# Attention of the second block by pairs of heads: scores alternately on two row halves, values as two column strips

## Chip, cores and metric

The kernel is one program on one NeuronCore of a Trainium2 chip. The metric is the device time of one execution, in microseconds (us). The profile is that of one execution, with its own span.

## What is computed

Two blocks follow one another, each of two layers, on 256 tokens of 1024 features. The change touches only the attention of the second block. It has 16 heads of 64 features in three families, and three kinds of scores. Cut to that:

```python
def fox_attention(q, k, v, log_f):            # 4 heads, with a forget gate
    s = q @ k.T * ATTN_SCALE + c_q - c_k       # c = cumsum(log_f)
    p = softmax(s where kpos <= qpos); return p @ v

def dilated_attention(q, k, v):               # 4 heads
    # softmax over three dilated windows, joined by their log sums

def nsa_attention(...):                       # 8 heads in 2 groups, with gates gb
    o_c = p_c @ v_cmp                          # compressed keys and values (15 windows)
    o_s = p_s @ v_sel; o_w = p_w @ v_win       # selected blocks; window
    return gb[..., 0:1] * o_c + gb[..., 1:2] * o_s + gb[..., 2:3] * o_w

# hybrid_mixer: mix = concatenate([o_fox, o_nsa, o_dil]); return mix @ w_out
```

## The kernel before

All activations are kept transposed, features on partitions and the 256 tokens along the free dimension. Large weight products are done in three matmuls per 128 rows: a rounded upper part and a lower part of weights and activations. A weight block of 128x1024 is loaded by SyncE into one of six slots `RING`, rounded by ScalarE (`uppers`, L1127) into `WH` and its remainder formed by GpSimd (`lowers`, L2496) in `RINGL`. `project` (L393) runs the 24 matmuls of a block.

Each engine has its own instruction order, written out by hand as loops over rounds; the engines meet by semaphores. `attention2` exists three times: for TensorE (L1015), ScalarE (L1668) and VectorE (L2364). It runs once in each layer of the second block. Its 24 `UNITS` (L295) are four `fox` heads, four `dil`, eight `win` and eight `sel`; two following units share one tile of Q and K (`QK[:, q, :]`), one on partitions 0 to 63, the other on 64 to 127 (`par`).

A unit passes through these steps, each in a later round i:

- `weigh(i)`: TensorE adds the mask (a matmul of the identity with a bfloat16 mask of 384 columns), for `fox` the forget gate on four rows, and the scores on 64 rows, 128 and 256 columns, all into one bank `w2`. VectorE takes the maxima (L2369) and ScalarE the exponential (L1674) into one of four buffers `PQ`, with the sums.
- `scale(i - 1)`: VectorE divides by the sums (L2375).
- `turn_over(i - 3)`: three transposes (L1037, by L368) into a bank `t2`, copied into `PB` by ScalarE for even units and by VectorE for odd ones.
- `values(i - 4)`: TensorE multiplies by the values. The stationary operand `VX[:, 0, v, :]` has the 128 features of both heads of the pair, so one half of the result's 128 partitions is of use for each unit; the two units write columns 0 to 255 and 256 to 511 of a bank. After the second unit, ScalarE copies the two useful quarters into `MIX` (L1690), or VectorE adds them for `sel` (L2406). `sel` units have one more product on 15 rows, with the compressed values.

Between these steps, in the rounds named in `TILE_AT`, `HIDDEN_AT`, `FOLD_AT` and `MIX_AT`, TensorE does projections of later tiles (`tile2`), their rotation (`rotate2`), the compression (`compress_hidden` with four column strips of 32, `compress_fold`, `compress_out`, `compressed`, `compressed_over`) and parts of the output projection (`mix_rows`).

Banks are handed out in turn by `take` (L343), among `in_turn[0]` banks: 6, from round 10 on 4, from round 14 on 3. TensorE waits in `take` until the last user of that bank has been read. After the loop `mix_rest` (L927) takes bank 7, which `values` used.

## Time and profile before

| | us |
|---|---|
| median of 3 runs (3038.22 to 3042.14) | 3041.12 |
| span of the profiled execution | 3040.4 |
| TensorE busy | 2869.7 |
| `attention2`, first layer (2235.43 to 2372.64) | 137.21 |
| `attention2`, second layer (2651.52 to 2796.73) | 145.21 |

The span is the time from the first to the last instruction of one execution. Busy times of TensorE are modelled for its pipelined matmuls: of two that overlap, the start of the next one less the start of the first tells what the first one costs. A profile row of a matmul names the operands' tiles, so the mask is `PS<-Z`, scores are `PS<-AR 64*128` (64 rows of the array, 128 columns of it), values `PS<-AR 128*128 128x256`, a strip of 32 columns `128*32`. A float32 matmul shows as two instructions.

### The profile page before, as it was taken

The page shows a single profiled execution, that of the slowest core. Times are in us where ns is not written, and L with a number is a line of the kernel's source. Part 1 is how long each engine was busy: PE and PEld are TensorE (multiplying, and loading weights), DVE is VectorE, ACT ScalarE, POOL GpSimd, SP SyncE. Part 2 cuts the span into 40 slices and gives each one's busy share as a digit, 9 for nine tenths or more (in the row PEclk, how much of TensorE's full clock was granted, in tenths as well). Part 3 has the DMA queues.
Part 4 walks back from the last instruction along what each step waited for, and adds up shares of the span by engine and source line. Part 5 has one row for each costly group of instructions (what it writes and reads, how often), then busy time and mean ns, then how long its engine had stood idle before and what let it go on. Part 6 is the DMA issues. An engine that isn't in the chain of part 4 may idle for free.

```text
span 3040.4 us, 45574 instructions
## 1 busy us (share of the span) xinstructions
PE 2869.7 (94%) x19100; PEld 2462.3 (81%) x19100; DVE 1300.0 (43%) x2725; ACT 1323.9 (44%) x2220; POOL 1380.3 (45%) x646
## 2 busy tenths in 40 slices
PE   7999998899999999998999899899998999999998
PEld 5778876688876888877788698899986799877898
DVE  3777767532234111015677653332236341164440
ACT  3254433323424322225454346444554564544563
POOL 3432030244432543435422176578652488532686
PEclk9999999999999999999999999999999999998999
DMA  6332022133324343334211154445443255431454
GB/s 238 117 104 81 28 77 81 45 118 97 118 79 168 118 145 125 116 117 172 91 54 42 42 160 147 125 157 181 151 134 108 91 182 173 130 130 51 133 181 123
DMA packets 103555, 359.50 MB, mean 118 GB/s; under 512 B 11126, under 2 KB 17526, under 8 KB 102840
## 3 DMA queue, kind: packets, MB, share of 16 engines
q1 hardware_dynamic: 103352, 356.60, 36.1%
q8 instruction: 151, 2.47, 0.3%
q14 instruction: 52, 0.43, 0.0%
HBM read 355.51 MB, written 1.05 MB: 117 GB/s over the span
## 4 chain that ended last, share of the span: by engine, by line
PE 83%; DVE 7%; ACT 5%; POOL 3%; issue 1%; DMA 1%; SPq 0%; ACTq 0%; DVEq 0%
PE PS L357 83%; POOL RINGL L2496 2%; ACT AR L1147 1%; DVE AR L1779 1%; ACT WH L1127 1%; PE PS L368 1%; ACT XT L1147 1%; DVE SM L2013 1%; ACT L1147 1%; DVE XT L1779 1%; DVE AR L1783 0%; POOL HTR L2501 0%; DVE AR L1787 0%; DVE AR L1940 0%; DVE AR L2032 0%
## 5 line engine op out<-in xcount | busy, mean ns | idle before, releaser
L2496 POOL TENSOR_TENSOR RINGL<-RING,WH 128x1024 fp32r<-128x1024 f32 (+1 forms) x554 | 1299.1, 2357 | 1549.0 <-ACT WH L1127 1548.3
L357 PE MATMUL PS<-HTR,WH 128*128 128x256 f32 (+2 forms) x2736 | 877.0, 322 | 0.0
L1127 ACT ACTIVATE WH<-RING 128x1024 fp32r<-128x1024 f32 (+1 forms) x554 | 568.6, 1035 | 653.9 <-PE PS L357 524.3
L357 PE MATMUL PS<-HTH,WH 128*128 128x256 f32 (+1 forms) x2336 | 749.4, 322 | 25.5 <-POOL RINGL L2496 21.4
L357 PE MATMUL PS<-HTH,RINGL 128*128 128x256 f32 (+1 forms) x2336 | 727.4, 317 | 4.1 <-POOL RINGL L2496 4.1
L357 PE MATMUL PS<-ARR,WH 128*128 128x256 f32 (+2 forms) x2688 | 693.4, 326 | 18.0 <-ACT WH L1127 5.8
L357 PEld LDWEIGHTS PS<-HTR,WH 128*128 128x128 f32 (+1 forms) x2736 | 524.9, 192 | 40.4 <-issue 2.6
L357 PEld LDWEIGHTS PS<-ARR,WH 128*128 128x128 f32 (+1 forms) x2688 | 468.5, 192 | 65.1 <-issue 15.7
L357 PEld LDWEIGHTS PS<-HTH,WH 128*128 128x128 f32 x2336 | 449.7, 193 | 67.4 <-issue 30.8
L357 PEld LDWEIGHTS PS<-HTH,RINGL 128*128 128x128 f32 x2336 | 445.0, 192 | 33.5 <-POOL RINGL L2496 5.3
L357 PE MATMUL PS<-ARR,RINGL 128*128 128x256 f32 (+1 forms) x1472 | 467.0, 327 | 1.5 <-POOL RINGL L2496 1.5
L1147 ACT ACTIVATE AR<-PS 128x512 f32<-128x512 f32 (+5 forms) x418 | 193.0, 480 | 393.5 <-PE PS L357 387.0
L357 PEld LDWEIGHTS PS<-ARR,RINGL 128*128 128x128 f32 x1472 | 275.8, 189 | 27.6 <-POOL RINGL L2496 1.9
L357 PE MATMUL PS<-AR 128*128 128x256 f32 (+6 forms) x1016 | 246.6, 374 | 25.6 <-DVE AR L2032 16.3
L1779 DVE TENSOR_TENSOR AR<-AR,PS 128x512 f32<-128x512 f32 (+2 forms) x92 | 48.8, 530 | 504.6 <-PE PS L357 476.0
L357 PEld LDWEIGHTS PS<-AR 128*128 128x128 f32 (+3 forms) x1016 | 165.6, 193 | 73.5 <-issue 29.2
L1787 DVE SCALAR_TENSOR_TENSOR AR<-PS,CVW,AR 128x255 f32<-128x255 f32 (+1 forms) x176 | 84.9, 483 | 148.0 <-ACT AR L1147 144.7
L1787 DVE SCALAR_TENSOR_TENSOR XT<-XT,AR 128x512 f32<-128x512 f32 (+1 forms) x32 | 34.0, 1067 | 225.3 <-ACT AR L1147 225.3
L1779 DVE TENSOR_TENSOR AR<-AR 128x256 f32<-128x256 f32 (+1 forms) x158 | 100.5, 655 | 42.1 <-ACT AR L1147 40.3
L1147 ACT ACTIVATE MG<-PS 128x448 f32<-128x448 f32 (+2 forms) x128 | 69.4, 546 | 106.4 <-PE PS L357 105.7
L1787 DVE SCALAR_TENSOR_TENSOR PS<-Z,CVW,PS 128x482 f32<-128x482 f32 (+9 forms) x150 | 110.8, 738 | 4.9
L357 PE MATMUL PS<-AR,CM 128*32 128x64 f32 (+5 forms) x1500 | 92.8, 270 | 15.0 <-ACT AR L1147 11.0
(195 smaller groups left out, 3407.8 us busy)
## 6 DMA issues: line engine op xcount, KB each, us to landing
RING<-w_ada_in SPq DMA_DIRECT2D x96, 512.0 KB, 3.6
RING<-w_up_in SPq DMA_DIRECT2D x88, 512.0 KB, 4.2
RING<-w_gates_in SPq DMA_DIRECT2D x48, 512.0 KB, 3.5
RING<-w_ff_gate_in SPq DMA_DIRECT2D x44, 512.0 KB, 4.2
RING<-w_ff_up_in SPq DMA_DIRECT2D x44, 512.0 KB, 3.7
RING<-w_glu_in SPq DMA_DIRECT2D x32, 512.0 KB, 4.3
RING<-w_ff_down_in SPq DMA_DIRECT2D x32, 512.0 KB, 3.5
RING<-w_in_in SPq DMA_DIRECT2D x32, 512.0 KB, 3.6
```

The costliest lines, as they stand in the source:

```text
L357: return e.matmul(out_, lhsT, rhs, start=start, stop=stop)
L368: return e.transpose(out_, in_, IDENT[0:n, 0:n])
L1127: e.activation(RINGS[name][:, j, 0:width], RING[:, b % NSLOT, 0:width], ACT.Copy).then_inc(*a_upper.up(b))
L1147: return e.activation(out_, in_, f, bias=bias, scale=scale)
L1779: return e.tensor_tensor(out_, a, b, op)
L1787: return e.scalar_tensor_tensor(out=out_, in0=a, scalar=s, in1=b, op0=op0, op1=op1)
L2013: e.tensor_reduce(MXC[:, c], ps("score", l, who, u)[:, 0:n], AXX, ALU.max).then_inc(*d_att.up("rmax", l, who, u))
L2496: e.tensor_tensor(RINGL[:, i, 0:width], RING[:, i, 0:width], RINGS[name][:, j, 0:width], ALU.subtract).then_inc(*g_lower.up(b))
```

## The change

TensorE's `weigh` runs in even rounds only and does two units: both masks, both gates, then the scores alternately on partitions 0 to 63 and 64 to 127, into two banks. `values` runs in odd rounds for both units of a pair. Its stationary operand is cut to the 64 features of each unit, and the result is written to partitions 0 to 63 and 64 to 127 of one bank, columns 0 to 255. So one copy (or addition) of 128x256 takes the place of two of 64x256. In `sel` units the product with the compressed values is issued ahead of the wait for `PB`. ScalarE and VectorE do `weigh` for two units in even rounds, and VectorE does `scale` for two in odd rounds. `PQ` has six buffers rather than four. The bank counter starts anew at rounds 10 and 14, ahead of `weigh`.

```diff
-        PQ = [AR[:, 13824 + 384 * i:14208 + 384 * i] for i in range(4)]
+        PQ = [AR[:, a:a + 384] for a in (13824, 14208, 14592, 14976, 18944, 19328)]
...
+                    both = [(u + par, slice(64 * par, 64 * par + 64),
+                             take("w2", l, u + par, until=(a_mix, "exp", l, u + par))) for par in range(2)]
...
+                    for _, _, o in both:
+                        mm(o[:, 0:384], IDB, DQ if kind == "dil" else MQ, True, False)
                     if kind == "fox":
                         pe.wait_ge(*a_mix.to("ct8", l))
+                        for n, _, o in both:
+                            one = IDENT[0:4, n:n + 1].to_broadcast([4, P])
+                            mm(o[:, 0:128], one, CT8[:, 0:128], False, False)
+                            mm(o[:, 128:384], one, CT8[:, 0:256], False, False)
+                    for _, r, o in both:
+                        mm(o[:, 0:128], QK[r, q, 0:128], QK[r, k, 0:128], False, False)
+                    for n, r, o in both:
+                        mm(o[:, 128:384], QK[r, q, 128:256], QK[r, k, 0:256], False, True).then_inc(
+                            *p_mix.up("score", l, n))
...
                 def values(u):
-                    if par == 0:
-                        bank(mix_bank(u), "mix", l, u, until=(d_mix if kind == "sel" else a_mix, "mix", l, u + 1))
-                    o = banks[mix_bank(u)][:, 256 * par:256 * par + 256]
-                    pe.wait_ge(*(d_mix if u % 2 else a_mix).to("pb", l, u))
+                    bank(mix_bank(u), "mix", l, u, until=(d_mix if kind == "sel" else a_mix, "mix", l, u + 1))
+                    halves = [slice(64 * par, 64 * par + 64) for par in range(2)]
+                    o = banks[mix_bank(u)]
                     if kind == "sel":
                         pe.wait_ge(*a_mix.to("pct", l, 3))
-                        mm(o, VC, PCT[:, 2 * (o_ - 2) + par, :], True, False)
-                    mm(o, VX[:, 0, v, :], pt[:, 0:256], first, False)
-                    mm(o[:, 128:256], VX[:, 1, v, :], pt[:, 256:384], False, last).then_inc(*p_mix.up("value", l, u))
+                        for par, c in enumerate(halves):
+                            mm(o[c, 0:256], VC[:, c], PCT[:, 2 * (o_ - 2) + par, :], True, False)
+                    pe.wait_ge(*a_mix.to("pb", l, u))
+                    pe.wait_ge(*d_mix.to("pb", l, u + 1))
+                    for par, c in enumerate(halves):
+                        mm(o[c, 0:256], VX[:, 0, v, c], PB[(u + par) % 4][:, 0:256], first, False)
+                    for par, c in enumerate(halves):
+                        mm(o[c, 128:256], VX[:, 1, v, c], PB[(u + par) % 4][:, 256:384], False, last).then_inc(
+                            *p_mix.up("value", l, u + par))
...
                 for i in range(ROUNDS2):
-                    if i < 24:
+                    if i in (10, 14):
+                        turn[0], in_turn[0] = 0, {10: 4, 14: 3}[i]
+                    if i < 24 and i % 2 == 0:
                         weigh(i)
...
-                    if 0 <= i - 4 < 24:
-                        values(i - 4)
+                    if 0 <= i - 4 < 24 and i % 2:
+                        values(i - 5)
...
-                        copy(MIX[0:64, o_, :], b[0:64, 0:256])
-                        copy(MIX[64:128, o_, :], b[64:128, 256:512]).then_inc(*a_mix.up("mix", l, u))
+                        copy(MIX[:, o_, :], b[:, 0:256]).then_inc(*a_mix.up("mix", l, u))
...
-                        tt(MIX[0:64, o_, :], MIX[0:64, o_, :], b[0:64, 0:256], ALU.add)
-                        tt(MIX[64:128, o_, :], MIX[64:128, o_, :], b[64:128, 256:512], ALU.add).then_inc(
-                            *d_mix.up("mix", l, u))
+                        tt(MIX[:, o_, :], MIX[:, o_, :], b[:, 0:256], ALU.add).then_inc(*d_mix.up("mix", l, u))
...
-                    if i < 24:
+                    if i < 24 and i % 2 == 0:
                         weigh(i)
-                    if 0 <= i - 1 < 24:
+                        weigh(i + 1)
+                    if i < 24 and i % 2:
                         scale(i - 1)
+                        scale(i)
```

## Rows read from the trace of the kernel before

**Rows 1.** The page, parts 1 (busy us, share, instructions) and 4 (the chain)
```profile
PE 2869.7 (94%) x19100; PEld 2462.3 (81%) x19100; DVE 1300.0 (43%) x2725; ACT 1323.9 (44%) x2220; POOL 1380.3 (45%) x646
...
PE 83%; DVE 7%; ACT 5%; POOL 3%; issue 1%; DMA 1%; SPq 0%; ACTq 0%; DVEq 0%
```

**Rows 2.** Windows by rounds: both layers; stretch, length, busy per engine, clock, DMA
```profile
2235.43:2304.17 68.74, 67.25 (x478) 56.57 (x476) 47.59 (x143) 32.24 (x87) 24.53 (x11) 1.00 0.35 113
2304.17:2325.82 21.65, 17.82 (x129) 13.61 (x126) 10.56 (x34) 15.40 (x37) 7.03 (x3) 0.92 0.50 180
2325.82:2334.88 9.06, 9.06 (x69) 7.77 (x66) 6.63 (x31) 2.43 (x10) 0.00 (x0) 1.00 0.01 2
2334.88:2345.60 10.72, 8.07 (x43) 5.31 (x40) 5.41 (x15) 5.43 (x17) 2.34 (x1) 0.84 0.14 49
2345.60:2363.28 17.68, 17.68 (x106) 13.12 (x104) 9.23 (x36) 8.57 (x28) 4.22 (x2) 1.00 0.12 39
2363.28:2372.64 9.36, 7.19 (x36) 4.70 (x34) 5.26 (x14) 1.34 (x4) 0.48 (x1) 1.00 0.10 40
...
2651.52:2726.64 75.12, 71.69 (x478) 59.51 (x476) 47.76 (x143) 32.24 (x87) 24.52 (x11) 0.93 0.30 102
2726.64:2748.46 21.82, 19.25 (x129) 15.11 (x126) 10.58 (x34) 15.39 (x37) 7.03 (x3) 0.84 0.51 181
...
2784.30:2796.73 12.43, 10.57 (x35) 6.69 (x33) 5.25 (x14) 1.34 (x4) 0.48 (x1) 0.65 0.08 32
```

**Rows 3.** TensorE's timeline, rounds 11 and 12: start, busy, line, operation, tiles
```profile
2302.13 1.07 PE L357 MATMUL PS<-RING,AR 128*32 128x256 f32 x16
2303.13 0.55 PE L368 MATMUL PS<-CM,AR 128*128 128x128 f32 x3
2303.51 0.82 PE L357 MATMUL PS<-AR 128*128 128x256 f32 x4
2304.17 0.33 PE L357 MATMUL PS<-Z 128*128 128x384 bf16 x1
2304.42 0.92 PE L357 MATMUL PS<-AR 64*128 64x128 f32 x4
2305.27 0.70 PE L357 MATMUL PS<-AR,CM 128*128 128x256 f32 x2
```

**Rows 4.** TensorE's timeline: the forget gate of one head
```profile
2240.62 0.92 PE L357 MATMUL PS<-AR,CM 4*128 4x128 f32 x4
```

**Rows 5.** TensorE's timeline, round 16: two masks of 128 columns, and what follows
```profile
2326.93 0.29 PE L357 MATMUL PS<-Z 128*128 128x128 bf16 x2
2327.05 1.92 PE L357 MATMUL PS<-AR 128*128 128x32 f32 x16
```

**Rows 6.** TensorE's timeline, round 20: values of a sel head, and the next mask
```profile
2350.09 1.54 PE L357 MATMUL PS<-AR 15*128 15x256 f32 x6
2351.47 0.33 PE L357 MATMUL PS<-Z 128*128 128x384 bf16 x1
```

**Rows 7.** TensorE's timeline: waits, idle time and its end in brackets
```profile
2295.49 1.07 PE L357 MATMUL PS<-RING,AR 128*32 128x256 f32 x16 [1.49 <-DVE AR L1779]
...
2339.85 1.80 PE L368 MATMUL PS<-CM,AR 128*15 128x128 f32 x11 [2.40 <-ACT AR L1674]
...
2372.64 0.39 PE L357 MATMUL PS<-ZR,WH 128*128 128x256 f32 x1 [0.94 <-DVE AR L1779]
```

**Rows 8.** Timelines of VectorE and GpSimd: stopped rotation, GpSimd's block, two additions
```profile
2266.36 2.58 DVE L1779 TENSOR_TENSOR AR<-AR 128x256 f32<-128x256 f32 x1
...
2266.30 2.36 POOL L2496 TENSOR_TENSOR RINGL<-RING,WH 128x1024 fp32r<-128x1024 f32 x1 [3.13 <-ACT WH L1127]
...
2354.64 0.85 DVE L1779 TENSOR_TENSOR AR<-AR,PS 64x256 f32<-64x256 f32 x2 [0.28 <-PE PS L357]
```

**Rows 9.** The chain in order of time, round 15: maxima of VectorE, exponential of ScalarE
```profile
2322.95 0.63 DVE SM L2369 x2
...
2323.81 0.92 ACT AR L1674 x4
```

More of the change, by code:

```diff
@@ L2375, in scale @@
                     kind, par, q, k, v, o, br, _ = UNITS[u]
-                    pq = PQ[u % 4]
+                    pq = PQ[u % 6]
                     dve.wait_ge(*a_mix.to("exp", l, u))
@@ L2416, in attention2 @@
                 for i in range(ROUNDS2 + 1):
-                    if i < 24:
+                    if i < 24 and i % 2 == 0:
                         weigh(i)
-                    if 0 <= i - 1 < 24:
+                        weigh(i + 1)
+                    if i < 24 and i % 2:
                         scale(i - 1)
+                        scale(i)
                     if i - 1 in TILE_AT and TILE_AT[i - 1] in ROTATED:
```

26 lines of the change are left out of this document (6 added, 20 removed).

## Prediction

> **What bounds the kernel now.** I read the page first. TensorE is busy for 94% of the span, and 83% of the chain that ended last are its matmuls [rows 1]. VectorE, ScalarE and GpSimd are each busy for less than half. So the end moves only if TensorE's own sequence gets shorter or waits less. The change touches one stage, `attention2`, which runs once in each of the two layers of the second block. I cut it into stretches at the matmul that adds the mask of a head (`PS<-Z`, 384 columns), since each round of the loop begins with it [rows 2]. The first layer's stage lasts 137.2 us (the six stretches added), and in it TensorE is busy for 127.1. The remaining 10 us are named waits, a few of which are shown [rows 7]. The second layer runs the same instructions; its stretches differ where the granted clock was lower: rounds 0 to 11 took 75.12 us at 0.93 against 68.74 at 1.00, and the tail 12.43 at 0.65 against 9.36 at 1.00 [rows 2].
>
> **The price of the pieces**, as differences of starts within one round [rows 3]. The two matmuls of the values of one head (four instructions, 768 columns) take 2304.17 - 2303.51 = 0.66 us. The two matmuls of its scores have the same columns, on 64 rows of the array, and take 2305.27 - 2304.42 = 0.85, so 0.2 is for going into and out of that shape. The mask takes 0.25 when scores follow. Without a change of shape, two masks of 128 columns take 0.12 [rows 5], so 384 columns 0.18. The Trainium skill, page "TensorEngine Tiling (Array Packing)", section Key Properties, says that a change of the tiling mode drains TensorE; the trace agrees (0.66 against 0.85), and the rule speaks against the new strips of the values.
>
> What strips gain is shown by the compression's matmuls on four column strips of 32: 16 instructions of 256 columns in 3.13 - 2.13 = 1.00 us [rows 3]. A single one costs 0.66 x 256/768 = 0.22, so one after the other they were 3.5 us; they run four at a time, in 0.88 plus 0.12 for the shape.
>
> **Scores.** Before, a pair of heads costs 2 x (0.25 + 0.85) = 2.20 us. After, the masks cost 0.18 + 0.25, and the eight instructions lie alternately on rows 0 to 63 and 64 to 127, into two banks. No row shows two row halves at once. The bounds are full overlap, 0.85 for both, and none, 0.85 + 0.66 = 1.51. I take full overlap, because the strips, the nearest case, do overlap. So 1.28 a pair: 0.92 saved, by 12 pairs 11.0 us a layer; without overlap 0.26 a pair, 3.1. The forget gate on four rows (0.92 busy, like the scores [rows 4]) keeps all its work for both heads and saves one change of shape in each of two pairs, 0.4.
>
> **Values.** Before, 2 x 0.66 = 1.32 a pair. After, two strips of 64 columns of the array at once: 0.66, plus 0.12 to 0.35 for the change into the strip shape and back; I take 0.9, saving 0.4 in each of 8 pairs, 3.3. Without overlap it would be 1.32 + 0.25, 0.25 worse. The `sel` heads have a further 256 columns on 15 rows; one costs 2351.47 - 2350.09 = 1.38 [rows 6], a pair 2.76. After: 0.44 + 0.66 + 0.4 for two changes of shape = 1.5; 1.26 saved in each of 4 pairs, 5.0. TensorE's work thus shrinks by 11.0 + 0.4 + 3.3 + 5.0 = 19.7 us a layer.
>
> **Evictions.** Two copies of 64x256 by ScalarE become one, and two additions of VectorE (0.85 together [rows 8]) one of about 0.43. Only the latter lies on the path, at the end, where bank 7 is waited for.
>
> **What the new order makes wait.** A softmax takes, from the end of the scores, 2323.81 - 2322.95 = 0.86 on VectorE, then 0.92 on ScalarE [rows 9]. For a pair the second exponential ends 1.28 + 0.86 + 2 x 0.92 = 4.0 us or a little less after the round's start. Stretch by stretch:
>
> Rounds 0 to 11. TensorE's own saving up to the first compression matmul (6 score pairs, of which the second head of the last stood later before; 2 gates; 3 value pairs) is about 6 us. It arrives earlier, but VectorE must have made `XW`: TensorE waited 1.49 for it [rows 7], behind a VectorE that is without pause since round 5, in part because one 0.42 us addition lasted 2.58 while GpSimd ran a 2.36 us one started at 2266.30 [rows 8]. In that order VectorE's two rounds cost 7.4 of work and up to 2 x 2.2 of such stops, against 9.8 of TensorE after the change: it may or may not keep up. I take 5 of the 6. Rounds 10 and 11: scores of head 11 and the value pairs give 1.5, and the waits of `t2` (bank 0) and `rot2` (bank 1) for the exponentials 10 and 11, behind the late VectorE, take 1.2. Sum: 68.74 - 5.3.
>
> Rounds 12 to 15 (21.65). Two score pairs save 1.8, two value pairs 0.8; the reset of the bank counter takes the head of bank 3 away from the first `mix_rows`, and of the 3.8 us in which TensorE idles there (21.65 - 17.82 busy) I take most to go, 2.9, with 1.0 of the cost of the half clock; but `take` for head 15 now waits for the copy of `t2` 10 on ScalarE, behind two exponentials, a table load and a weight copy: 1.5 by their durations. So 1.8 + 0.8 + 2.9 + 1.0 - 1.5 = 5.0 off.
>
> Rounds 16 and 17 (9.06): the values of heads 12 and 13 wait for the copy of 13, which VectorE does after the whole `compressed` chain; 1.3 of the 1.3 saved is given back. 0.
>
> Rounds 18 and 19 (10.72, with 2.0 of it from the clock of 0.84 by the price below). Before, the third `pct` waited 2.40 for an exponential [rows 7]. After, exponential 19 is done at about 4.0, the last two `pct`, `t2` 15 and 16 and the values end at 6.7 to 7.7: 3.0 off in the first layer, 1.5 in the second.
>
> Rounds 20 to 23 (17.68, no idle): two score pairs 1.84, two `sel` pairs 2.5: 4.4 off.
>
> Rounds 24 to 27 (9.36): three transposes 1.1, two value pairs 3.0, two waits for the addition 0.45 each: 5.0, so 4.4 off.
>
> Sum: 5.3 + 5 + 0 + 3.0 + 4.4 + 4.4 = 22.1 and 20.6 in the second layer, 42.7. It exceeds 19.7 a layer because waits go too. For stops of VectorE that fall elsewhere I give back about 2.5. Against the profiled run: 3040.4 - 40.2 = 3000.2; the median of the three runs, 3041.1, is 0.7 above that span, so about 3000.
>
> The queues that the moved steps pass: ScalarE's `weigh(i + 1)` now stands ahead of `tile2(i)`'s copy and of the next weight's rounding. It delays them by up to 1.8 us; GpSimd idles over 2 us between its blocks there (24.53 busy of 68.74 [rows 2]), so they are hidden; if not, 1 us a pair. No DMA is moved; SyncE waits for the same blocks.
>
> **The rivals.** (1) *The row halves don't overlap*, the strips do. For: no row shows it. Against: the strips. Scores save 0.26 a pair rather than 0.92: 7.9 a layer, of which some 2 lie in waits: 3012.
> (2) *VectorE and the softmax chain become the bound.* The first stretch gains nothing (10.6), and two stops of 2.2 in each layer fall onto TensorE's waits: 3000 + 10.6 + 8.8 = 3019. For: no pause in VectorE before `XW`. Against: its 47.59 of 68.74 in that stretch.
> (3) *Nothing overlaps*, so the change doesn't do what it says. Scores save 3.1, gates 0.4, `sel` pairs 2.76 - 2.6 = 0.2 each, 0.6; the 8 other value pairs lose 2.0, the new bank waits 2 more: 3040. The Trainium skill, page "TensorE: Matmul & The Clock Gate", section The mechanism (packing small matmuls), says that weight loads overlap running matmuls only where the row group differs, and that matmuls start in the order of the program; two column strips share their row group, and by that rule the values would gain nothing. The trace speaks against it: the 16 strip matmuls took 1.00 us.
> (4) *Slower, by the clock.* The shorter work leaves TensorE less filled, and the granted clock falls through both stages. Price: 75.12 - 68.74 = 6.4 us for 0.07 less over 75 us, that is 1.2 us for each us and unit of clock. Both stages last 240 us after the change; from a mean of 0.94 to 0.70 this costs 0.24 x 240 x 1.2 = 69, so 3069. It decides from a mean of about 0.79 down. For: the tail at 0.65 in one layer. Against: the stretches with most idle time in the first layer stand at 0.92 (3.8 of 21.65) and 1.00 (2.2 of 9.36) [rows 2].
>
> **How the numbers follow.** Chances: forecast 0.62, (1) 0.13, (2) 0.12, (3) 0.05, (4) 0.08. About 0.2%, 6 us, is what a measurement of this kernel can tell from no change. Faster is the forecast, (1) and (2): 0.87; same is (3); slower is (4). The low end has the clock at 1.00 in both stages: at that price the stretches under 1.00 cost (0.08 x 21.65 + 0.16 x 10.72 + 0.07 x 75.12 + 0.16 x 21.82 + 0.35 x 12.43) x 1.2 = 20 [rows 2], of which 3 are counted above; most of the rest, 14, gives 2986. The high end is (2) with 5 for overlap that is only partial: 3024. The two ends leave out (3), (4) and a few in a hundred on either side.
>
> **What would show it.** The scores of a pair, eight instructions on 64 rows, in 0.85 us from first to next start (1.5: rival 1). The value pair, eight instructions on 64 columns, in 0.7 to 1.0, a `sel` pair in 1.5. Rounds 20 to 23 without idle time in about 13.3, the tail in 5. TensorE's wait ahead of the first compression matmul between 0 and 3 us. A mean clock of each stage at 0.9 or more. I am wrong if the idle time of TensorE in a stage grows from 10 us to over 20, or if the clock is under 0.8.

## The result, and the profile after

| | us |
|---|---|
| changed kernel, median of 4 runs (3023.75 to 3030.83) | 3026.89 |
| kernel before, median of the 4 runs beside it | 3039.72 |
| ratio, with its 95% interval | 0.9954 [0.9943, 0.9966] |
| span of the profiled execution | 3021.9 |
| forecast (range) | 3000.0 (2986 to 3024) |

The change is faster by 12.8 us, a third of the 40 that I forecast, and the time lies outside the range. The page of the changed kernel, parts 1 and 4, answers [rows 1]:

```profile
PE 2827.2 (94%) x19100; PEld 2426.8 (80%) x19100; DVE 1323.3 (44%) x2717; ACT 1314.7 (44%) x2204; POOL 1382.4 (46%) x646
...
PE 78%; DVE 11%; ACT 7%; POOL 3%; issue 1%; DMA 1%; SPq 0%; DVEq 0%; ACTq 0%
```

TensorE works 42.5 us less (forecast 2 x 19.7), but the span shrank by 18.5 only. By stages it is 17.7 us in the first (127.07 to 109.33) and 24.2 in the second (134.72 to 110.55), where the mean clock also rose, from 0.91 to 0.95. In the chain TensorE fell from 83% to 78% and VectorE rose from 7% to 11%. VectorE's busy time rose by 23 us although it has fewer instructions. That is the first thing to explain.

The windows by rounds answer [rows 2]; stretch, length, then the busy time of TensorE, its weight loads, VectorE, ScalarE and GpSimd, and the clock:

```profile
2234.78:2305.46 70.68, 62.23 (x478) 51.94 (x476) 56.74 (x147) 30.22 (x84) 25.16 (x11) 0.98 0.35 108
2305.46:2322.91 17.45, 13.95 (x128) 9.59 (x127) 10.49 (x34) 12.82 (x33) 3.90 (x2) 1.00 0.65 228
2322.91:2334.78 11.87, 8.53 (x67) 6.84 (x67) 9.58 (x32) 5.33 (x14) 5.46 (x3) 0.94 0.14 46
2334.78:2342.65 7.87, 6.18 (x43) 3.37 (x41) 3.03 (x13) 4.47 (x14) 0.00 (x0) 0.87 0.00 0
2342.65:2355.38 12.73, 12.73 (x107) 9.69 (x105) 9.03 (x31) 6.37 (x21) 2.35 (x1) 1.00 0.16 51
2355.38:2364.25 8.87, 5.71 (x35) 2.68 (x34) 6.20 (x13) 1.75 (x6) 2.49 (x1) 0.80 0.13 46
...
2651.02:2721.70 70.68, 62.30 (x477) 52.00 (x475) 56.75 (x147) 30.22 (x84) 25.17 (x11) 0.98 0.36 110
```

| stretch, first layer | before | forecast | after |
|---|---|---|---|
| rounds 0 to 11 | 68.74 | 63.4 | 70.68 |
| 12 to 15 | 21.65 | 16.7 | 17.45 |
| 16, 17 | 9.06 | 9.1 | 11.87 |
| 18, 19 | 10.72 | 7.7 | 7.87 |
| 20 to 23 | 17.68 | 13.3 | 12.73 |
| tail | 9.36 | 5.0 | 8.87 |
| sum | 137.21 | 115.1 | 129.47 |

Three stretches came as forecast, three did not: the long first one (7.3 us off), rounds 16 and 17 (2.8) and the tail (3.9). In the first, VectorE's busy time went from 47.59 to 56.74, and TensorE, which had been idle for 1.5 us, was idle for 8.5. The second layer's stage takes 129.29, 15.9 less than before.

**Where the 18.5 us lie.** The first stage gives 7.7, the second 15.9, what lies ahead of the first 0.7 and behind the second 2.1; the stretch between the two takes 7.9 back. It has the same instructions in both kernels. Windows between the stages, and two cuts in them, of the changed kernel:

```profile
2364.25:2651.02 286.77, 272.37 (x2270) 259.81 (x2271) 79.84 (x190) 151.62 (x252) 201.68 (x100) 0.95 0.47 147
...
2574.00:2595.00 21.00, 19.43 (x174) 18.49 (x174) 1.00 (x3) 8.07 (x14) 11.15 (x6) 1.00 0.49 146
2595.00:2617.00 22.00, 17.16 (x120) 14.00 (x121) 9.23 (x25) 7.55 (x19) 5.09 (x6) 0.53 0.00 1
```

and of the kernel before:

```profile
2372.64:2651.52 278.88, 265.91 (x2270) 253.86 (x2270) 79.82 (x190) 151.80 (x252) 201.65 (x100) 0.99 0.47 151
...
2595.00:2617.00 22.00, 18.64 (x198) 15.59 (x196) 10.14 (x26) 10.25 (x23) 7.55 (x8) 1.00 0.24 74
```

The changed kernel gets a mean of 0.53 over 22 us here, so 1.2 instead of 2.4 GHz for most of them, after 21 us at full clock with TensorE busy for 19.43. The kernel before had much of its half clock in the second stage, in several places (rounds 0 to 11 at 0.93, 12 to 15 at 0.84, the tail at 0.65), and took 8.0 us longer there than in the first [rows 2]. Now the second stage has a mean of 0.95 rather than 0.91, and the stretch ahead of it 0.95 rather than 0.99. So much of the 15.9 is clock, and the gain of a stage at like clocks is nearer 7.7. That the one loss is the price of the other is not shown.

**The prices.** TensorE's timeline of the changed kernel: masks, scores and what follows; values of a pair and what follows; a `sel` pair and what follows; gates of both heads and what follows.

```profile
2342.65 0.50 PE L357 MATMUL PS<-Z 128*128 128x384 bf16 x2
2343.08 0.93 PE L357 MATMUL PS<-AR 64*128 64x128 f32 x8
2343.93 0.38 PE L357 MATMUL PS<-ZR,WH 128*128 128x256 f32 x1
...
2276.49 0.87 PE L357 MATMUL PS<-AR 128*64 128x256 f32 x8
2277.29 0.50 PE L357 MATMUL PS<-Z 128*128 128x384 bf16 x2
...
2347.65 1.45 PE L357 MATMUL PS<-AR 15*64 15x256 f32 x12
2349.03 0.50 PE L357 MATMUL PS<-Z 128*128 128x384 bf16 x2
...
2245.36 1.57 PE L357 MATMUL PS<-AR,CM 4*128 4x128 f32 x8
2246.86 0.93 PE L357 MATMUL PS<-AR 64*128 64x128 f32 x8
```

The scores of two heads take 0.85 us, what one took before [rows 3]; the masks 0.43, the values of a pair 0.80 (forecast 0.9), a `sel` pair 1.38 (1.5), the gates 1.50. Both overlaps are whole. Rivals 1 and 3 fall here.

**The waits.** TensorE's timeline, with the idle time and its end in brackets, answers [rows 7]:

```profile
2241.52 0.70 PE L357 MATMUL PS<-AR,CM 128*128 128x256 f32 x2 [0.82 <-ACT AR L1155]
...
2272.70 0.67 PE L357 MATMUL PS<-AR,CM 128*128 128x256 f32 x2 [1.12 <-ACT AR L1155]
...
2284.86 0.67 PE L357 MATMUL PS<-AR,CM 128*128 128x256 f32 x2 [2.83 <-ACT AR L1155]
...
2333.32 1.52 PE L357 MATMUL PS<-AR 128*64 128x256 f32 x8 [2.53 <-DVE AR L2407]
...
2359.07 1.45 PE L357 MATMUL PS<-AR 15*64 15x256 f32 x12 [2.58 <-DVE AR L1787]
```

The first three are the rotation of odd rounds, which waits for ScalarE's raw copy of the tile. Before, the scores of an odd head stood between the tile and its rotation and hid that copy. The wait of 1.49 ahead of the first compression matmul [rows 7] is gone. The other two are for VectorE: the copy of `t2` 13, and the addition that frees bank 7.

**VectorE and GpSimd.** Their timelines, and below them those of rounds 16 and 23:

```profile
2272.89 2.13 DVE L1787 TENSOR_TENSOR ARR<-AR,ZR 128x256 fp32r<-128x256 f32 x1 [0.71 <-ACT ZR L1155]
2274.94 2.47 DVE L2388 SCALAR_TENSOR_TENSOR AR<-AR,Z 128x128 f32<-128x128 f32 x1
...
2272.35 4.90 POOL L2504 TENSOR_TENSOR RINGL<-RING,WH 128x1024 fp32r<-128x1024 f32 x2 [7.05 <-ACT WH L1135]
...
2329.86 2.50 DVE L1787 TENSOR_TENSOR SM<-SM,AR 128x2 f32<-128x2 f32 x8
2355.99 2.11 DVE L1787 TENSOR_TENSOR SM<-SM,AR 128x2 f32<-128x2 f32 x1
...
2329.48 2.36 POOL L2504 TENSOR_TENSOR RINGL<-RING,WH 128x1024 fp32r<-128x1024 f32 x1 [3.47 <-ACT WH L1135]
2355.59 2.49 POOL L2504 TENSOR_TENSOR RINGL<-RING,WH 128x1024 fp32r<-128x1024 f32 x1 [5.61 <-ACT WH L1135]
```

Two blocks of GpSimd run in a row, and each stops one instruction of VectorE until it ends: 0.3 to 0.4 us of work last 2.1 to 2.5. Even an instruction on 2 columns (0.16 us elsewhere) lasts 2.11; it stands ahead of the addition for bank 7, and that is the tail's wait. I count instructions of VectorE of 1.7 us and more, without the row of eight window additions, which takes 2.2 unstopped. The first stage had 7, of which 5 in rounds 0 to 11; it now has 13 and 9. Six more stops of about 2 us are more than the rise of VectorE's busy time in the stage (84.7 to 95.1). The Trainium skill, page "SBUF — State Buffer", section Who interferes with whom, says that VectorE's two-port modes and its instructions with two inputs in SBUF share a port pair with GpSimd, one blocking the other for a whole instruction. The trace agrees: the stopped ones read SBUF (128x2 and 128x256 elements alike), and the maxima, which read the accumulators, keep their 0.31 us each.

Two theories came out of this. **S**: VectorE is late because GpSimd's blocks stop it more often. **O**: the new order is what costs, since the rotation waits for ScalarE's copy and the roundings come in pairs.

### The profile page after: what moved, and what is told of

It is laid out like the page before. It is cut to its first block, busy times and chain, and to the rows that moved or that the text cites. A ratio compares the mean times of both kernels' runs of the same rounds, so it can differ in the third digit from the quotient of the medians.

```text
span 3021.9 us, 45542 instructions
## 1 busy us (share of the span) xinstructions
PE 2827.2 (94%) x19100; PEld 2426.8 (80%) x19100; DVE 1323.3 (44%) x2717; ACT 1314.7 (44%) x2204; POOL 1382.4 (46%) x646
## 4 chain that ended last, share of the span: by engine, by line
PE 78%; DVE 11%; ACT 7%; POOL 3%; issue 1%; DMA 1%; SPq 0%; DVEq 0%; ACTq 0%
PE PS L357 78%; POOL RINGL L2504 2%; DVE AR L1787 2%; ACT AR L1155 2%; ACT WH L1135 1%; ACT AR L1682 1%; DVE AR L1791 1%; ACT L1155 1%; DVE PS L1795 1%; DVE SM L1787 1%; ACT XT L1155 1%; DVE SM L2021 1%; DVE XT L1787 1%; DVE AR L2388 1%; DVE HT L1787 1%
## 5 line engine op out<-in xcount | busy, mean ns | idle before, releaser
L357 PEld LDWEIGHTS PS<-ARR,WH 128*128 128x128 f32 (+1 forms) x2688 | 466.7, 191 | 63.8 <-issue 15.9
L1155 ACT ACTIVATE AR<-PS 128x512 f32<-128x512 f32 (+7 forms) x402 | 187.1, 484 | 420.9 <-PE PS L357 414.5
L1787 DVE TENSOR_TENSOR AR<-AR,PS 128x256 f32<-128x256 f32 (+1 forms) x84 | 45.4, 541 | 492.4 <-PE PS L357 454.3
L357 PE MATMUL PS<-AR 128*128 128x256 f32 (+9 forms) x1016 | 199.5, 379 | 36.7 <-DVE AR L2040 16.3
L357 PEld LDWEIGHTS PS<-AR 128*128 128x128 f32 (+4 forms) x1016 | 127.7, 181 | 80.1 <-issue 20.5
L1787 DVE TENSOR_TENSOR AR<-AR 128x256 f32<-128x256 f32 (+1 forms) x158 | 94.0, 614 | 42.1 <-ACT AR L1155 40.2
```

The source lines that it names most:

```text
L357: return e.matmul(out_, lhsT, rhs, start=start, stop=stop)
L1155: return e.activation(out_, in_, f, bias=bias, scale=scale)
L1787: return e.tensor_tensor(out_, a, b, op)
```

## The experiments

"Stage" is the first layer's `attention2`, with its rounds 0 to 11 in front. Ratios are to the kernel before, run beside each.

| | median us (runs) | ratio [95%] | rounds 0 to 11 | stage |
|---|---|---|---|---|
| before | 3039.72 (4) | 1 | 68.74 | 137.21 |
| after | 3026.89 (4) | 0.9954 [0.9943, 0.9966] | 70.68 | 129.47 |
| e1_before_short | 3017.97 (4) | 0.9930 [0.9914, 0.9947] | 67.18 | 131.58 |
| e2_after_short | 3001.29 (4) | 0.9875 [0.9860, 0.9890] | 63.62 | 118.32 |
| e3_late_rotation | 3021.06 (4) | 0.9941 [0.9927, 0.9956] | 69.93 | 129.83 |
| e4_copy_first | 3025.30 (4) | 0.9954 [0.9939, 0.9969] | 74.07 | 132.67 |
| e5_before_pairs | 3039.10 (10) | 0.9999 [0.9988, 1.0010] | 71.53 | 140.61 |
| e6_scores_only | 3037.61 (10) | 0.9986 [0.9976, 0.9995] | 70.44 | 135.16 |
| e7_values_only | 3032.03 (6) | 0.9967 [0.9952, 0.9981] | 71.04 | 136.61 |
| e8_not_alternate | 3022.48 (4) | 0.9944 [0.9923, 0.9964] | 70.73 | 129.38 |
| e9_scale_scalar | 3030.54 (7) | 0.9971 [0.9960, 0.9982] | 67.15 | 133.17 |
| e10_scale_late | 3030.97 (11) | 0.9975 [0.9966, 0.9984] | 66.91 | 133.50 |
| e11_scale_late_tail | 3043.46 (12) | 1.0014 [1.0004, 1.0024] | 66.90 | 137.91 |
| e12_scale_part | 3013.03 (5) | 0.9906 [0.9891, 0.9921] | 67.19 | 123.89 |
| e13_scale_part_late | 3012.61 (4) | 0.9905 [0.9891, 0.9918] | 66.88 | 123.33 |
| e14_windows_early | 3018.09 (5) | 0.9920 [0.9907, 0.9934] | 69.80 | 128.88 |
| e15_before_scale | 3035.86 (11) | 0.9980 [0.9971, 0.9989] | 67.71 | 137.27 |
| e16_round_early | 3035.75 (11) | 0.9983 [0.9974, 0.9992] | 75.25 | 135.08 |
| e17_round_early_scale | 3024.82 (5) | 0.9936 [0.9923, 0.9950] | 72.34 | 129.86 |

**GpSimd's blocks shortened, in both kernels** (e1, e2). The remainder of these blocks is formed for 256 of 1024 columns only. TensorE issues all its matmuls, with columns that it reads again (an edit not shown here), so the lower parts of these products are left out:

```diff
+                    if b in ({stage_block["w_in2", d, t] for d in range(DEPTH) for t in TILE_AT.values()}
+                             | {stage_block["w_mix_k", d, n] for d in range(DEPTH) for n in range(4)}):
+                        width = 256
                     e.tensor_tensor(RINGL[:, i, 0:width], RING[:, i, 0:width], RINGS[name][:, j, 0:width],
                                     ALU.subtract).then_inc(*g_lower.up(b))
```

> The kernel before, with GpSimd's remainder formed for 256 of 1024 columns only in the blocks of w_in2 (the 12 tiles of the rounds) and w_mix_k; TensorE reads those columns again, so the lower parts of these products are wrong. Every instruction of TensorE stays. Theory S (stops: VectorE stands still while GpSimd works on a block, and the change made these stops more costly): the additions of 2.6 us in rounds 5 to 9 fall to under 1 us, but TensorE loses only its one wait for XW: rounds 0 to 11 from 68.7 to about 67.3. Theory O (order: TensorE's rotation at the start of an odd round waits for ScalarE's copy, whatever GpSimd does): the same here.

> The changed kernel with the same shortened remainder (lower parts wrong). Theory S: VectorE's busy time in rounds 0 to 11 falls from 56.7 to under 45, TensorE's waits there from 8.4 to under 3: 70.7 goes to about 64.5, and against the kernel before with short blocks the change gains 3 us or more in this stretch. Theory O: the waits for the copy of the raw tile at the start of rounds 1, 3 and 5 (0.82, 0.56, 0.24) and most of those in rounds 7 and 9 (1.12, 2.83) stay: 69 or more.

Windows of rounds 0 to 11, first of e1:

```profile
2232.78:2299.96 67.18, 67.18 (x477) 56.56 (x476) 39.98 (x143) 32.33 (x87) 7.40 (x10) 1.00 0.36 114
```

and of e2:

```profile
2233.18:2296.80 63.62, 60.40 (x477) 50.51 (x476) 41.25 (x147) 30.30 (x84) 7.32 (x10) 1.00 0.38 122
```

The stops are gone from both in these rounds, and VectorE's busy time falls by 15.5 us in the changed kernel, by 7.6 in the one before. The changed kernel gains 25.6 us by it, the other 21.8. Between the two the change brings 16.7 us rather than 12.8, and 13.3 in the first stage rather than 7.7. The direction is that of S. A good part of the 21.8 is a gain of the kernel before too, and these kernels do less work.

The other stretches of e2 (rounds 12 to 15, 16 and 17, 18 and 19, 20 to the end) tell more:

```profile
2296.80:2312.63 15.83, 13.74 (x129) 9.58 (x127) 9.26 (x34) 12.83 (x33) 2.07 (x3) 1.00 0.70 245
2312.63:2321.82 9.19, 7.74 (x66) 6.54 (x67) 6.54 (x29) 5.33 (x14) 0.84 (x2) 1.00 0.17 58
2321.82:2328.76 6.94, 5.26 (x42) 2.95 (x41) 3.61 (x16) 4.47 (x14) 0.00 (x0) 1.00 0.00 1
2328.76:2351.50 22.74, 19.59 (x140) 12.84 (x138) 15.22 (x44) 8.12 (x26) 4.84 (x2) 0.87 0.14 47
```

With the rounds 0 to 11 in front these are 63.62, 15.83, 9.19, 6.94 and 22.74 us, where the forecast had 63.4, 16.7, 9.1, 7.7 and 18.3. So with the short blocks every stretch but the last comes as forecast or up to 0.9 us below, and in the last two stops are left, by blocks that this edit doesn't shorten; the wait for bank 7 is still 2.58 us. Of the waits for the raw copy in rounds 1 to 9, 2.4 us are left of 5.6: that is O's part, and the rest came from the stops as well.

**The order on TensorE and ScalarE** (e3, e4, e8):

The first is e3 (TensorE, odd rounds), the second e4 (ScalarE), the third e8 (TensorE).

```diff
+                    late = i % 2 == 1 and i in TILE_AT
+                    if late:
+                        tile2(l, TILE_AT[i], h)
                     if i - 1 in TILE_AT and TILE_AT[i - 1] in ROTATED:
                         rotate2(l, TILE_AT[i - 1])
-                    if i in TILE_AT:
+                    if i in TILE_AT and not late:
                         tile2(l, TILE_AT[i], h)
...
-                product("w_in2", l, i)
+                if i in FIRST_TILES:
+                    ahead("w_in2", l, i)
+                act.wait_ge(*p_block.to("w_in2", l, i))
                 copy(QK[:, i, :], ps("w_in2", l, i)[:, 0:256]).then_inc(*a_mix.up("raw", l, i))
+                if i not in FIRST_TILES:
+                    ahead("w_in2", l, i)
...
-                    for _, r, o in both:
+                    for n, r, o in both:
                         mm(o[:, 0:128], QK[r, q, 0:128], QK[r, k, 0:128], False, False)
-                    for n, r, o in both:
                         mm(o[:, 128:384], QK[r, q, 128:256], QK[r, k, 0:256], False, True).then_inc(
```

> The changed kernel, with TensorE's rotation in odd rounds issued behind that round's tile instead of ahead of it. Nothing else is changed. Theory O: the waits for the raw copy (5.6 us in rounds 1 to 9, 0.6 in round 11) go: 70.7 goes to 65 to 66 in rounds 0 to 11. Theory S: VectorE stays stopped by GpSimd's pairs of blocks, XW and the rotated tiles come as late as before, and the wait moves: 69 to 71.

> The changed kernel, with ScalarE's copy of the raw tile ahead of the rounding of the next weight block in the 12 tiles of the rounds, not behind it. GpSimd's blocks, which follow the roundings, are then 4 to 5 us apart rather than in pairs. Theory S: fewer stops of VectorE fall on its long stretches; VectorE busy 57 to about 50, rounds 0 to 11 at 65 to 67. Theory O: the copy comes 1.05 us earlier in even rounds: waits of 0.82, 0.56, 0.24 and 1.12 go, 2.83 falls to 1.8: about 67. The two differ in VectorE's busy time, not in the sum.

> The changed kernel with the two heads' scores one after the other (128 and 256 columns of the first head, then of the second) instead of alternately; the pairs stay. If an idle row half takes its next matmul as soon as that is queued, the order plays no part: 0.85 us for the eight instructions, as in the changed kernel. If matmuls start strictly in the order of the program, the second head starts behind the first one's last start: some 1.2 to 1.3 us, and 12 x 0.4 us a layer lost where TensorE bounds (rounds 20 to 23: 12.7 to 13.5).

e3 takes the waits for ScalarE away: rounds 0 to 7 go from 42.51 to 38.03 us with TensorE busy throughout, which is all of its own saving. Then TensorE stands still once, ahead of the masks of heads 10 and 11:

```profile
2268.45:2300.35 31.90, 23.94 (x184) 18.69 (x183) 25.66 (x77) 9.29 (x30) 7.65 (x4) 0.89 0.31 108
...
2286.09 0.80 PE L357 MATMUL PS<-Z 128*128 128x384 bf16 x2 [5.42 <-DVE AR L1790]
```

Rounds 8 to 11 take 31.90 us where they took 28.17. So O is right for where TensorE waits in rounds 0 to 7 and wrong for what the time is: VectorE, which is busy for 25.66 of these 31.90, has to deliver the rotated tile of round 8 before head 10, whoever waited earlier. e4 is a miss. It puts 1.7 us between the two blocks; the first stage still has 12 stops (13), and the wait for the raw copy in round 9 is 3.09 us. In the changed kernel it is thus no gain to take the blocks apart; e5 below asks the same the other way round. e8 keeps the price (0.87 us from the first score matmul to the next group) and the time: the alternation plays no part, the halves overlap in either order.

```profile
2252.86 0.93 PE L357 MATMUL PS<-AR 64*128 64x128 f32 x8
2253.73 0.70 PE L357 MATMUL PS<-AR,CM 128*128 128x256 f32 x2
```

In e8's program the 256 columns of the first head stand ahead of the second head's 128. TensorE's groups of instructions between 2252.90 and 2253.18 us of its trace show four score instructions of 128 columns, which are those of both heads, and none yet of 256:

```profile
L357 PE MATMUL PS<-AR 64*128 64x128 f32 x4 | 0.5, 322 | 0.0
```

So the second head's matmul did not wait for those that stand ahead of it in the program.

**Parts of the change alone** (e5: the kernel before with ScalarE's roundings two at a time in odd rounds; e6: the change with the old `values`; e7: the kernel before with only the new `values`). The first edit is e5's, the second what e6 takes back of the change, beside the body of `values` and its evictions, and what e7 alone puts in.

```diff
+            EVEN_TILES = {t for n, t in TILE_AT.items() if n % 2 == 0}
...
-                product("w_in2", l, i)
+                if i not in EVEN_TILES:
+                    ahead("w_in2", l, i)
+                act.wait_ge(*p_block.to("w_in2", l, i))
...
-                    if 0 <= i - 4 < 24:
-                        values(i - 4)
+                    if 0 <= i - 4 < 24 and i % 2:
+                        values(i - 5)
```

> The kernel before, in which ScalarE rounds the weight blocks of the 12 tiles two at a time, in odd rounds, so that GpSimd's blocks follow one another in pairs as in the changed kernel. TensorE's and VectorE's orders are as before. Theory S (the stops of VectorE by GpSimd's pairs are what the change pays): rounds 0 to 11 in the first layer from 68.7 to 70 or more, the wait for XW from 1.5 to 3 or more. Theory O (TensorE's and ScalarE's new order is what it pays): within 0.5 of 68.7.

> The changed kernel with the values as before: one head at a time, 128 columns of the array, two evictions. The pairs of scores, exponentials and scalings stay. Both theories: the loss sits in this part. Rounds 0 to 11 at 70 to 71.5 as in the changed kernel, though its values cost 0.5 a pair more; rounds 20 to 23 at 17.7 - 1.8 = 15.9.

> The kernel before with only the values by pairs, as two column strips and one eviction; masks, scores, exponentials and scalings as before, four buffers PQ. Both theories: nothing of the loss. Rounds 0 to 11 at 67.5 to 68.5, rounds 20 to 23 at 17.7 - 2.7 = 15.0, the tail at 5 to 6 instead of 9.4; the whole 14 to 18 us under the kernel before, which is as much as the whole change brings.

e5 changes nothing in the time, but its rounds 0 to 11 take 71.53 us against 68.74, with VectorE busy for 52.18 rather than 47.59 and a wait of 2.80 us for `XW` rather than 1.49, at a clock of 0.98. That is what S expected of this stretch. So blocks in pairs do cost VectorE time, even in the kernel before; e4 only shows that taking them apart again doesn't give it back in the changed one. By the ratios the scores alone bring 0.0014, the values alone 0.0033, and the whole 0.0046, so the two add up: 4, 10 and 14 us. e7's time misses the 14 to 18 us expected. The scores save TensorE 11 us in each layer, most of the work saved, and bring the least, for two reasons. What they save lies in the rounds in which VectorE is late (rounds 0 to 11 take 70.44 in e6), and the stretch between the stages, with its interval of half clock, takes 288.1 us in e6 against 278.9 before and 279.0 in e7. The values save in the tail: rounds 20 to the end take 23.27 in e7, 27.04 before (29.12 in e6, at a clock of 0.83). Rounds 0 to 11 of e7 are 2.5 us above what I expected, partly by a clock of 0.88 in rounds 8 to 11; the rest is not explained.

**VectorE relieved, with nothing left out** (e9 to e13):

VectorE's `scale` loses its last lines and ScalarE gets a `scale` of its own, behind `tile2` in odd rounds:

```diff
-                    dve.wait_ge(*d_mix.to("rec", l, u))
-                    for qt, w in HALVES:
-                        t = ts(pq[:, w], pq[:, w], RC[:, u, qt:qt + 1], None, ALU.mult)
-                    t.then_inc(*d_mix.up("weighed", l, u))
...
+                def scale(u):
+                    act.wait_ge(*d_mix.to("rec", l, u))
+                    for qt, w in HALVES:
+                        t = copy(PQ[u % 6][:, w], PQ[u % 6][:, w], scale=RC[:, u, qt:qt + 1])
+                    t.then_inc(*a_mix.up("weighed", l, u))
...
+                    if i < 24 and i % 2:
+                        scale(i - 1)
+                        scale(i)
```

e10, e11 and e13 have e3's order too. In e11 VectorE's `values(i - 4)` stands ahead of its `scale` in rounds 21 and 23. e12 and e13 make the move only where `not 12 <= u < 20`.

> The changed kernel with the multiplication of the weights by the reciprocal (two instructions of a head, 0.55 us, 24 heads of a layer) moved from VectorE to ScalarE, behind the raw copy in odd rounds. Nothing is left out. Theory S (VectorE loses its time to GpSimd's blocks, so it is the engine that is late): VectorE's busy time in a stage falls by 13 us and more, as fewer of its instructions can be stopped, from 95 to about 81; rounds 0 to 11 fall from 70.7 to 67 to 69 us, the end of the stage by 1 us; time 3014 to 3020, ratio to before about 0.992. Theory O (the rotation of odd rounds waits for ScalarE's copy, whatever VectorE does): VectorE's load plays no part and ScalarE has more to do, rounds 0 to 11 stay at 70.7 or rise, time 3026 to 3032.

> As e9, and TensorE issues the rotation of odd rounds behind the tile's products, as in e3. Theory S: rounds 0 to 7 stay at 38.0 us as in e3 (TensorE busy throughout), and what e3 then lost in the wait for the windows (5.42 us) shrinks by the 1.1 us that VectorE saves in each of the five pairs of rounds ahead of it and a stop or two, to 0 to 2 us; rounds 0 to 11 come to 65 to 67 us against 69.9 of e3; time 3008 to 3015, ratio about 0.990. Theory O: the windows are late for another reason (the order in which TensorE feeds the last tiles), the wait stays over 4 us and the time at 3018 to 3023.

> As e10, and in rounds 21 and 23 VectorE does the addition of the values ahead of the two reciprocals and their products with the gates, which in the changed kernel stood ahead of it and of which one was stopped for 2.1 us by GpSimd's block. Theory S: TensorE's wait of 2.6 us for bank 7 in the last rounds goes to under 1, rounds 20 to the end come to about 20 us against 21.6 to 22.9; time 2 to 4 us under e10. If instead the stop falls on the addition itself or on the next copy, the wait stays, and the time equals that of e10 within 1 us.

> As e9, but ScalarE does the multiplication only for the heads of the first half (u under 12) and the last four (u from 20), where e9's stages were shorter; for heads 12 to 19 VectorE does it as in the changed kernel. Theory S, with e9's loss put down to ScalarE's own queue in rounds 12 to 19 (the compression's copies stood behind the weights there, TensorE waited 5.53 us): rounds 0 to 11 67.2 us as in e9, rounds 12 to 15 17.5 and 16 to 19 18.3 to 19.7 as in the changed kernel, rounds 20 to the end 19.5 as in e9; a layer 123 to 124.5 us against 129.4, time 3013 to 3018. Rival: the sum of VectorE's and ScalarE's work sets the time and what one gives the other loses; then the layer stays at 129 to 131 us and the time at 3024 to 3030.

> As e12, and TensorE issues the rotation of odd rounds behind the tile's products, as in e3 and e10. Rounds 0 to 7 38.0 us, 0 to 11 66.9 as in e10, rounds 12 to 15 19.1 as in e3, 20 to the end 19.5: time 3010 to 3016. If the wait for the windows alone sets rounds 0 to 11 (4.2 to 4.7 us in e10), this brings nothing over e12 there, and e12 and e13 differ by under 3 us.

In e9 and e10 rounds 0 to 11 came as S said (67.15 and 66.91), and the time did not: rounds 12 to 15 rose from 17.45 to 26.12 us. ScalarE's own queue was late there. Its multiplication waits 2.70 us for VectorE's reciprocal and its gate, with copies for TensorE queued behind it, and TensorE stands for 5.53:

```profile
2315.47 1.49 ACT L1155 ACTIVATE AR<-AR,SM 128x128 f32<-128x128 f32 x4 [2.70 <-DVE SM L1796]
...
2317.66 0.82 PE L357 MATMUL PS<-Z 128*128 128x384 bf16 x2 [5.53 <-ACT AR L1155]
```

e11 is a miss: instead of taking the tail's wait away it makes rounds 20 to the end 4.4 us longer in each layer (23.90 against 19.49), because the reciprocals, now behind the addition, hold up ScalarE's multiplication. In e12 VectorE keeps the heads 12 to 19. Its last stretch and the sum of its first stage:

```profile
2345.51:2365.01 19.50, 16.97 (x140) 11.99 (x138) 12.45 (x35) 10.92 (x34) 4.71 (x2) 1.00 0.17 55
sum 123.89, PE 106.05 PEld 82.29 DVE 84.72 ACT 71.75 POOL 39.43; mean PE 15.15 PEld 11.76 DVE 12.10 ACT 10.25 POOL 5.63
```

That is the 123 to 124.5 expected (the second stage takes 126.41, at a mean clock of 0.95 against 0.99), in 3013.03 us, 26 to 29 less than the kernel before and 14 less than the change alone. Rounds 20 to the end take 19.50 against 21.60 in the changed kernel and 27.04 before. e13 adds e3's order and brings 0.4 us more, within the noise: where TensorE waits makes next to no difference here.

**The control** (e15: e12's move in the kernel before) **and the place of the windows** (e14, on e13).

```diff
-        WINDOWS_AT, COMPRESS_AT, SCORES_AT, TURNED_AT = 9, 15, 16, 18
+        WINDOWS_AT, COMPRESS_AT, SCORES_AT, TURNED_AT = 8, 15, 16, 18
```

> The kernel before with the same move of the multiplication to ScalarE (u under 12 and from 20). Theory S: VectorE was no bound in most rounds of the kernel before (TensorE busy 43.3 of 43.3 us in rounds 0 to 7), so relieving it brings 0 to 4 us, time 3035 to 3040, ratio over 0.998. If the move is a gain of its own, whatever the change, it is worth here as much as in e12, 8 to 12 us, time 3028 to 3032, and then it is no evidence on the change.

> As e13, and VectorE builds the compression's windows in round 8 instead of round 9. If VectorE's order puts the windows late (theory S: it has some 46 us of work in the 53 us ahead of them, so each instruction ahead counts): TensorE's wait there goes from 4.2 to 4.7 us to 0 to 1.5, what is pushed back is the copies and weights of one pair; rounds 0 to 11 come to 63 to 65 us, time 3003 to 3010. If it only swaps one wait for another (the copies of the weights late instead): rounds 0 to 11 65.5 to 67.5 and the time within 2 us of e13.

e15 leaves the first stage at 137.27 us (137.21 before), though VectorE's busy time in it fell from 84.7 to 69.1 and the stops from 7 to 3. Its time is 6 us lower, more than the 0 to 4 that I expected: 4.8 lie in the second layer (140.44 against 145.21, in part the clock) and 3.0 ahead of the first stage. What lies ahead of the first stage takes between 2230.4 and 2241.1 us in these runs, so differences of a few us in the whole time are less sure than those of a stage. With the same relief in both, the change brings 3035.86 - 3013.03 = 22.8 us and 13.4 in the first stage. This is the cleanest evidence that VectorE is what the changed kernel waits for: the whole computation is kept, VectorE's load alone is moved, and that is worth 2 parts in a thousand before and 5 after. It doesn't weigh the stops by themselves, since the first stage still has 11 of 13; their part is told by e1 and e2. And 13.4 is not yet the 22.1 of the forecast.

e14 is a miss, and it shows that I had misread a wait. I took the stand of 4 to 5 us in e3, e10 and e13 for the compression's windows. It is for the scores of heads 10 and 11. In e3 their tile comes last, which VectorE rotates in round 9, the last of its work; in e10 and e13 (4.67 and 4.68 us) a copy of ScalarE comes last, about half a us behind that tile. Building the windows a round earlier only laid them in the path of two blocks of GpSimd (the row of eight additions takes 6.02 rather than 2.2), with a copy of `t2` queued behind:

```profile
2284.06 6.02 DVE L1799 TENSOR_TENSOR AR<-AR,Z 128x120 f32<-128x120 f32 x8
...
2290.59 1.55 PE L357 MATMUL PS<-AR 128*64 128x256 f32 x8 [5.69 <-DVE AR L2421]
```

**Where the blocks lie** (e16, and e17 with e12's move): ScalarE's rounding of an odd round done at the start of the next even round, ahead of the exponentials.

```diff
-                product("w_in2", l, i)
+                if i not in ODD_TILES:
+                    ahead("w_in2", l, i)
+                act.wait_ge(*p_block.to("w_in2", l, i))
...
+                    if i % 2 == 0 and i - 1 in TILE_AT:
+                        ahead("w_in2", l, TILE_AT[i - 1])
                     if i < 24 and i % 2 == 0:
                         weigh(i)
```

> The changed kernel with one order of ScalarE's changed: the rounding that it did at the start of an odd round is done at the start of the next even round, ahead of the exponentials, while ScalarE waits for the maxima; nothing is left out. Each pair of rounds has then one block of GpSimd's beside VectorE's maxima (read from the accumulators) and one behind the exponentials, instead of two in a row beside VectorE's scaling and rotation. If it is where the blocks lie (placement): the stops of VectorE of 1.7 us and more fall from 14 to 9 or fewer in the first layer's stage, rounds 0 to 11 fall from 70.7 to 66 to 68 us, time 3014 to 3020. If it is only how much of them there is (amount: the two engines' work for their common memory port is the same, VectorE has work almost all the time): 12 to 14 stops, rounds 0 to 11 at 69.5 to 72, time 3023 to 3030.

> As e16, with the multiplication of heads 0 to 11 and 20 to 23 on ScalarE as in e12 (67.2 us in rounds 0 to 11, time 3013.0). Placement: rounds 0 to 11 at 63.5 to 65.5 us, time 3004 to 3010. Amount: within 1 us of e12 a stage, time 3011 to 3016. If ScalarE becomes the late engine by the rounding ahead of its exponentials, rounds 0 to 11 rise over 68.

Both are worse than expected by the readings of placement and of amount. The first stage of e16 has 12 stops by the count above, one fewer than the 13 of the changed kernel, and rounds 0 to 11 rise to 75.25 us. A block now falls between the maxima of the two heads of a pair, on the instruction that scales two columns of maxima for the exponentials:

```profile
2256.44 2.11 DVE L1797 TENSOR_SCALAR SM<-SM 128x2 f32<-128x2 f32 x1
2258.47 0.61 DVE L2383 TENSOR_REDUCE SM<-PS 128x1 f32<-128x128 f32 x2
...
2258.59 0.37 ACT L1686 ACTIVATE AR<-PS,SM 128x128 f32<-128x128 f32 x1 [2.54 <-DVE SM L1797]
```

I had looked at the maxima, which aren't stopped, and not at the small instruction between them, which is. In e17 rounds 0 to 11 take 72.34 us, over the 68 that I expected if ScalarE became the late engine. It isn't late by its own queue: in four of these six pairs of rounds it stands idle ahead of its exponentials, for 1.69 to 2.60 us, and waits for the same small instruction. The number of stops hardly depends on the place in these three orders (13, 12 and 12 with 16 blocks of GpSimd in the stage): most blocks of a busy stretch find an instruction of VectorE to stop. What the place decides is which instruction, and who waits behind it.

## Why the prediction was wrong, by its steps

- **The price of the pieces, scores, values, evictions: right.** 0.85, 0.80 and 1.38 us against 0.85, 0.9 and 1.5; TensorE's busy time fell by 17.7 us in the first layer and by 24.2 in the second, where the clock helped, against 19.7.
- **Rounds 0 to 11: the step that failed**, "I take 5 of the 6". The stretch rose by 1.9 us instead of falling by 5.3. I had the numbers for it: VectorE's two rounds at 7.4 of work and up to 4.4 of stops against 9.8 of TensorE, and wrote that it may or may not keep up. 11.8 is more than 9.8, and I took the side that the sum speaks against. As the reason against rival 2 I gave the mean, 47.59 of 68.74. Rounds 6 and 7 of the kernel before, by themselves, speak for it: VectorE is busy for 10.67 us, TensorE for 11.00, and the change was to leave TensorE 9.8.

```profile
2267.78:2278.78 11.00, 11.00 (x79) 9.60 (x76) 10.67 (x29) 5.99 (x17) 4.07 (x3) 1.00 0.28 97
```

After the change VectorE is busy there for 10.56 of 11.74 us and in rounds 8 and 9 for 12.31 of 14.85. Nine stops fell in the stretch rather than five. A second part was not seen: with the odd head's scores gone, nothing hides ScalarE's raw copy from the rotation of odd rounds. e3 shows that this alone costs 4.5 us in rounds 0 to 7, and that it buys nothing while VectorE is late.

- **Rounds 12 to 15: right in the sum, in part by luck** (4.2 off, forecast 5.0; 4.4 in the second layer). The waits came otherwise. The one for bank 3 went (1.26 us) and the foreseen one for the copy of `t2` came (1.35 against 1.5), but another of 1.82 us, which I let go, stayed at 1.83; TensorE's idle time fell from 3.83 to 3.51 only.
- **Rounds 16 and 17: too small.** The wait for the copy of head 13 behind `compressed` was foreseen, its size not: 2.53 us, since a block of GpSimd now lies on that chain (row at 2329.86). Forecast 0, measured +2.8.
- **Rounds 18 to 23: right** (2.9 and 5.0 off; 3.0 and 4.4 forecast). Rounds 20 to 23 have no idle time in 12.73 us.
- **The tail: 0.5 us off, not 4.4.** TensorE's work shrank, but the addition for bank 7 waits behind a two-column instruction that is stopped for 2.11, and the stretch had a clock of 0.80 rather than 1.00. e12 gets 7.5 of the 8.8 us forecast for rounds 20 to the end.
- **The 2.5 us given back for stops: the mis-sized term.** The first stage alone misses the forecast by 14.4 us. e2, with all stops but two gone, takes 118.32 us there against the 115.1 of the forecast, so some 11 of the 14.4 go with the short blocks.
- **ScalarE's queue** ("hidden; if not, 1 us a pair"): the roundings moved together, as written, and e4 and e5 show what it does: in the changed kernel nothing is gained by taking the blocks apart, but in the kernel before the pairs cost 2.8 us in rounds 0 to 11 (71.53), of which 1.3 are the longer wait, though nothing in the whole time. "Hidden" was wrong: GpSimd had the time, and VectorE had not.
- **The clock: looked for in the stages only.** Their means didn't fall as in rival 4 (0.98 and 0.91 before, 0.96 and 0.95 after). But the stretch between them, which the forecast took as unchanged, lost 7.9 us by an interval of half clock. That is over a third of the 21.7 us by which the span misses the forecast.
- **The rivals.** Rival 2 named the mechanism, with a chance of 0.12, and gave 3019, since it let the stretch gain nothing where it lost. Of the signs, idle time in a stage "from 10 us to over 20" was met: 20.1 us in the first.

So the work saved was right and what it uncovered was not. What stays open: why e7's rounds 8 to 11 are long, and why the interval of half clock comes between the stages. That stretch between the stages took 283 to 289 us, at a clock of 0.94 to 0.98, in every kernel here with paired scores, and 279 to 281, at 0.98 or 0.99, in every one without (before, e1, e5, e7, e15), so it is tied to the change; no run tested how. Nor is all of the first stage's miss accounted for: with the relief of e12 and e15, or of e1 and e2, in both kernels the change brings 13.3 to 13.4 us there, and the forecast had 22.1; part of the difference are waits that e1 shortens in the kernel before too (its rounds 18 and 19 take 7.66 us, 10.72 before).

## What to carry to other kernels

Before shortening TensorE's work in a loop, add up for one round, the fullest and not the mean of a stretch, the work of the next engine *with* its stops, and compare that sum with TensorE's new round, not with its old one; if it is larger, it is the new bound, and 44% busy over the whole span says nothing. When VectorE and GpSimd both work from SBUF, count GpSimd's blocks: each can cost VectorE nearly its own length (about 2 of 2.4 us here) where it meets an instruction that works from SBUF, and the smallest instruction of VectorE can be the one that is held. Moving work from VectorE to ScalarE helped only in the rounds where ScalarE's queue had nothing urgent behind it.

## What I had not expected of the hardware

Two row halves overlap fully whether the matmuls alternate or come head by head in the program (0.85 and 0.87 us for both heads), and two column strips of 64 too (0.80 us for 1536 columns in all, 0.66 for 768 one after the other). An instruction of VectorE on 128x2 elements, 0.16 us when free, lasted 2.11 us beside a block of GpSimd. And with the new stage, a stretch whose instructions had not changed had some 20 us at half clock, and took 7.9 us more.
